# Attention stage of an encoder block: scores ahead of the inverse transform, head normalisation in three rounds, scores on 64-row halves

## What was changed

The scores of items 0 and 1 are issued ahead of the inverse transform, and those of later items in pairs, on the two 64-row halves of an unpadded `qT`, map c into bank 4 + c. The router bias and the modulation columns move into and ahead of the loop, and VectorE's work on the hyena output goes behind the first softmax difference. The normalisation of the first four heads is dealt out behind j = 5 and j = 6, its scaling before the copy of j = 7.

```diff
+            def scores(m):
+                if m:
+                    pe.wait_ge(S["s_sb"], 2 * m)
+                for j in (2 * m, 2 * m + 1):
+                    t, h = j // HEADS, j % HEADS
+                    for c in range(2):
+                        half = slice(64 * c, 64 * c + 64)
+                        last = mm(bank(4 + c, 256, (j % 2) * 256), qT[half, h, t * P:(t + 1) * P], kT[half, h, :],
+                                  start=True, stop=True)
+                    last.then_inc(S["s_ps"], 1)
+
             pe.wait_ge(S["Y_rdy"], 2)
+            pe.wait_ge(S["u_sb"], 10)
+            scores(0)
             pe.wait_ge(S["inv_in"], 16)
...
-                for c in range(2):
-                    last = mm(bank(4 + j % 2, 256, c * 256), qm[:, h, c, t * P:(t + 1) * P], kT[:, h, :],
-                              start=True, stop=True)
...
-            scores(0)
-            scores(1)
-
-            pe.wait_ge(S["u_sb"], 14)
-            pe.wait_ge(S["ada1_sb"], 1)
-            ada_cols(1, 0).then_inc(S["mc_ps"], 1)
-            pe.wait_ge(S["ada2_sb"], 2)
-            ada_cols(2, 1).then_inc(S["mc_ps"], 1)
-
-            pe.wait_ge(S["mc_sb"], 3)
...
+            def router_bias():
+                pe.wait_ge(S["mc_sb"], 3)
+                pe.wait_ge(S["wr_in"], 16)
...
+            pe.wait_ge(S["u_sb"], 14)
             attention_gate(0)
-            pe.wait_ge(S["yhy_rdy"], 1)
+            pe.wait_ge(S["ada1_sb"], 1)
+            ada_cols(1, 1).then_inc(S["mc_ps"], 1)
+            pe.wait_ge(S["ada2_sb"], 2)
+            ada_cols(2, 2).then_inc(S["mc_ps"], 1)
+            pe.wait_ge(S["v_sb"], 2)
             for j in range(2 * HEADS + 1):
                 if j < 2 * HEADS:
                     weights_T(j)
-                    if j + 2 < 2 * HEADS:
-                        scores(j + 2)
+                    if j % 2 == 0 and j + 2 < 2 * HEADS:
+                        scores(j // 2 + 1)
+                if j == 1:
+                    pe.wait_ge(S["yhy_rdy"], 1)
                 if j >= 1:
                     values(j - 1)
+                if j == 1:
+                    router_bias()
                 if j + 1 < KD:
                     attention_gate(j + 1)
...
-                        for r in range(2):
-                            last = A(qm[64 * r:64 * r + 64, h, r, :], src[64 * r:64 * r + 64, :], ACT.Identity,
-                                     bias=col(C_BQ + h, 64 * r, 64 * r + 64))
+                        last = A(qT[:, h, :], src, ACT.Identity, bias=col(C_BQ + h))
...
             logits(0)
-            for j in range(2 * HEADS):
+            logits(1)
+            difference(0)
+
+            v.wait_ge(S["yT_ps"], 1)
...
+            ada_columns(1, 1)
+            ada_columns(2, 2)
+
+            turned(0)
+            for j in range(1, 2 * HEADS):
                 if j + 1 < 2 * HEADS:
                     logits(j + 1)
                 difference(j)
+                if j == 7:
+                    head_scale(0)
                 turned(j)
-                if j == 5:
-                    head_norm(0)
+                if j == 1:
...
+                    v.wait_ge(S["rb_ps"], 1)
...
+                elif j == 5:
+                    head_squares(0)
+                    rstd_start(ors, oss, P)
+                    rstd_round(ors)
+                elif j == 6:
+                    rstd_round(ors)
+                    rstd_round(ors)
             head_turned(0)
-            head_norm(1)
+            head_squares(1)
+            rstd(ors, oss, P)
+            head_scale(1)
             head_turned(1)
```

More of the change, by code:

```diff
@@ L167, in build @@
         inv = at("inv").rearrange("p (f t) -> p f t", f=4)
-        qm = at("qm").rearrange("p (h c t) -> p h c t", h=HEADS, c=2)
+        qT = at("qm", 0, 1024).rearrange("p (h t) -> p h t", h=HEADS)
         kT = at("kt").rearrange("p (h t) -> p h t", h=HEADS)
@@ L254, in build @@
             gub_in bd_in fg_in out_done res_ps bd_sb
-            prm_zero qm_zero pad_zero prmT_ps prmT_sb sig_c silu_c
+            prm_zero  pad_zero prmT_ps prmT_sb sig_c silu_c
             f1_ps f2_ps f3_ps f4_ps ang_1 ang_2 ang_3 hid_1 hid_2 hid_3 filt_sb
@@ L480, in _ @@
             pool.wait_ge(S["filt_sb"], TT)
-            nc.gpsimd.memset(at("qm"), 0.0).then_inc(S["qm_zero"], 1)
             pool.wait_ge(S["kB_ps"], 2)
@@ L636, in _ @@
             last.then_inc(S["yT_ps"], 1)
[L639 to L642, removed]
-                for c in range(2):
-                    last = mm(bank(4 + j % 2, 256, c * 256), qm[:, h, c, t * P:(t + 1) * P], kT[:, h, :],
-                              start=True, stop=True)
-                last.then_inc(S["s_ps"], 1)
             def weights_T(j):
@@ L662, in values @@
                 last.then_inc(S["o_ps"], 1)
-            pe.wait_ge(S["u_sb"], 10)
-            pe.wait_ge(S["v_sb"], 2)
-            scores(0)
-            scores(1)
-            pe.wait_ge(S["u_sb"], 14)
-            pe.wait_ge(S["ada1_sb"], 1)
-            ada_cols(1, 0).then_inc(S["mc_ps"], 1)
-            pe.wait_ge(S["ada2_sb"], 2)
-            ada_cols(2, 1).then_inc(S["mc_ps"], 1)
-            pe.wait_ge(S["mc_sb"], 3)
[L677 to L681, removed]
             def attention_gate(i):
@@ L687, in attention_gate @@
                     if m == 1:
+                        pe.wait_ge(S["mc_sb"], 3)
+                    elif m == 2:
                         pe.wait_ge(S["rb_sb"], 1)
@@ L697, in attention_gate @@
                     last.then_inc(S["u_ps"], 1)
-            attention_gate(0)
-            pe.wait_ge(S["yhy_rdy"], 1)
+            def router_bias():
+                pe.wait_ge(S["mc_sb"], 3)
+                pe.wait_ge(S["wr_in"], 16)
+                for k in range(KD):
+                    last = mm(bank(2, E), modc[:, 1, 2 + k // 4, k % 4:k % 4 + 1].to_broadcast([P, P]), wr[:, k, :],
+                              start=(k == 0), stop=(k == KD - 1))
+                last.then_inc(S["rb_ps"], 1)
+            pe.wait_ge(S["u_sb"], 14)
+            attention_gate(0)
+            pe.wait_ge(S["ada1_sb"], 1)
[3 more added lines that the diff above has]
+            pe.wait_ge(S["v_sb"], 2)
             for j in range(2 * HEADS + 1):
@@ L1042, in evacuate @@
                 last.then_inc(S["u_sb"], 1)
-            act.wait_ge(S["qm_zero"], 1)
             act.wait_ge(S["pad_zero"], 2)
@@ L1076, in _ @@
                     act.wait_ge(S["u_ps"], 17 + m)
+                    if m == 0:
+                        act.wait_ge(S["yhy_rdy"], 1)
                     for c in range(2):
@@ L1173, in _, with rstd_start, rstd_round, rstd @@
             step = Steps(v, S["dve_step"])
-            def rstd(dst, src, n, done=None):
+            def rstd_start(dst, src, n):
+                w = dst.shape[1]
+                m = nwt[:, 0:w]
+                step(V.tensor_scalar(m, src, 1.0 / n, EPS, ALU.mult, ALU.add))
+                step(V.tensor_scalar(dst.bitcast(I32), m.bitcast(I32), -0.5, float(0x5F3759DF), ALU.mult, ALU.add))
+            def rstd_round(dst, done=None):
                 w = dst.shape[1]
                 m, t = nwt[:, 0:w], nwt[:, 4:4 + w]
[L1179 to L1187, removed]
-                    last.then_inc(done, 1)
+                step(V.scalar_tensor_tensor(t, dst, -0.5, dst, ALU.mult, ALU.mult))
+                step(V.tensor_tensor(t, t, m, ALU.mult))
+                last = V.scalar_tensor_tensor(dst, t, 1.5, dst, ALU.add, ALU.mult)
+                if done is None:
+                    step(last)
+                else:
+                    last.then_inc(done, 1)
+            def rstd(dst, src, n, done=None):
+                rstd_start(dst, src, n)
+                rstd_round(dst)
+                rstd_round(dst)
+                rstd_round(dst, done)
             v.wait_ge(S["prmT_ps"], 1)
@@ L1328, in _ @@
                 sig(v, V.tensor_tensor(Y[:, 2 + f, :], t0, t1, ALU.add), "Y_rdy", f + 1)
[L1330 to L1342, removed]
             v.wait_ge(S["lam_e"], 1)
@@ L1352, in logits @@
                 s = sc[j % 2]
-                v.wait_ge(S["s_ps"], j + 1)
+                v.wait_ge(S["s_ps"], 2 * (j // 2) + 2)
                 d = dist[:, t, :].unsqueeze(1).to_broadcast([P, 2, L])
-                sig(v, V.scalar_tensor_tensor(s, d, -8.0 * SLOPES[h], ps[:, 4 + j % 2, :].rearrange("p (c k) -> p c k", c=2),
+                sig(v, V.scalar_tensor_tensor(s, d, -8.0 * SLOPES[h], ps[:, 4:6, (j % 2) * 256:(j % 2) * 256 + 256],
                                               ALU.mult, ALU.add), "s_sb", j + 1)
@@ L1378, in turned, with head_squares, head_scale @@
                     .then_inc(S["aT_sb"], 1)
-            def head_norm(t):
+            def head_squares(t):
                 v.wait_ge(S["o_sq"], t + 1)
                 step(V.tensor_reduce(oss, at("bv").rearrange("p (h e) -> p h e", h=HEADS), AX.X, ALU.add))
-                rstd(ors, oss, P)
+            def head_scale(t):
                 if t:
@@ L1396, in _ @@
```

(28 more changed lines are left out.)

## The computation

```python
y = jnp.fft.irfft(vf * kf[None], n=2 * L, axis=1)[:, :L]          # hyena: y + v * d_skip, times x0
...
s = jnp.einsum('bqhcd,bkhcd->bhcqk', q_blk, kf) * scale            # c = 0, 1; d = 64
s = s - slopes[None, :, None, None, None] * dist[None, None, None]
p = jax.nn.softmax(s, axis=-1)
a = p[:, :, 0] - lam * p[:, :, 1]
return jnp.einsum('bhqk,bkhe->bqhe', a, vf)
...
out = rms_norm(out, subln_g) * (1.0 - lam_init)
...
merged = gts[:, :, 0] * (y_hy @ w_hy_out[l]) + gts[:, :, 1] * (y_at @ w_attn_out[l])
x = x + gate1 * (merged @ w_mix_out[l])
h = rms_norm(x, norm_ffn_g[l]) * (1.0 + scale2) + shift2
x = x + gate2 * moe_ffn(h, ...)                                    # top 4 of 32 experts
```

## Where the time went without the edit

| | |
|---|---|
| median of the timed runs | 1241.71 us |
| profiled execution, its own time | 1238.74 us |
| span of its trace | 1236.8 us |
| mean granted TensorE clock | 0.991 |
| TensorE products busy | 1132.6 us (92% of the span) |
| VectorE busy | 417.3 us (34%) |
| ScalarE busy | 155.0 us (13%) |
| read from HBM | 463.77 MB, 376 GB/s over the span |

### Its profile

The page is one execution under the profiler, slowest core; times in us unless marked ns, Lnnn a source line. Parts: engine busy times, 40 slices in busy tenths (PEclk is TensorE's granted clock), DMA queues, the critical chain, the costliest instruction groups (busy, mean ns, idle before and its releaser), DMA issues.

```text
span 1236.8 us, 13207 instructions
## 1 busy us (share of the span) xinstructions
PE 1132.6 (92%) x5377; PEld 525.0 (42%) x5377; DVE 417.3 (34%) x923; ACT 155.0 (13%) x336; POOL 2.4 (0%) x8
## 2 busy tenths in 40 slices
PE   3999999999999999999999999898989898889985
PEld 1588678866333333333333343333333333232322
DVE  3568236516513132331313142231313131313133
ACT  1112123403010101101010110101010101010102
POOL 0000000000000000000000000000000000000000
PEclk9999999998899999999999999999999999999999
DMA  9997941365899999999999999999999999999992
GB/s 341 367 398 308 392 153 69 136 252 228 326 424 430 428 427 428 428 426 429 427 428 428 427 429 426 429 428 427 430 427 428 428 427 428 427 427 430 426 425 119
DMA packets 49054, 465.59 MB, mean 376 GB/s; under 512 B 5466, under 2 KB 6220, under 8 KB 21100
## 3 DMA queue, kind: packets, MB, share of 16 engines
q1 hardware_dynamic: 45592, 461.09, 89.5%
q10 hardware_dynamic: 3412, 3.74, 1.0%
HBM read 463.77 MB, written 1.05 MB: 376 GB/s over the span
## 4 chain that ended last, share of the span: by engine, by line
PE 64%; DMA 27%; DVE 3%; ACT 3%; issue 1%; SPq 0%; ACTq 0%; DVEq 0%
DMA arena<-in_w_gate_up 27%; PE ps L842 20%; PE ps L860 14%; PE ps L599 8%; PE ps L823 5%; PE ps L722 2%; PE ps L744 2%; PE ps L869 2%; PE ps L694 2%; ACT arena L1137 2%; PE ps L831 1%; PE ps L593 1%; ACT arena L1130 1%; PE ps L562 1%; PE ps L877 1%
## 5 line engine op out<-in xcount | busy, mean ns | idle before, releaser
L842 PE MATMUL ps<-arena 128*64 128x512 f32 x2048 | 453.9, 597 | 25.7 <-DMA arena<-in_w_gate_up 25.7
L842 PEld LDWEIGHTS ps<-arena 128*64 128x64 f32 x2048 | 142.2, 137 | 335.3 <-issue 281.9
L860 PE MATMUL ps<-arena 128*64 128x512 f32 x1024 | 229.7, 601 | 11.0 <-ACT arena L1130 11.0
L1510 DVE TENSOR_SCALAR arena<-ps 128x512 f32<-128x512 f32 x32 | 22.1, 692 | 456.0 <-PE ps L842 456.0
L860 PEld LDWEIGHTS ps<-arena 128*64 128x64 f32 x1024 | 71.3, 138 | 147.7 <-issue 132.9
L1126 ACT ACTIVATE arena<-arena 128x512 f32<-128x512 f32 x32 | 20.1, 629 | 747.2 <-DVE arena L1510 747.2
L599 PE MATMUL ps<-arena 128*128 128x256 f32 x448 | 97.7, 379 | 0.0
L599 PEld LDWEIGHTS ps<-arena 128*128 128x128 f32 x448 | 84.9, 190 | 14.0 <-issue 2.5
L1549 DVE TENSOR_TENSOR arena<-ps,arena 64x512 f32<-64x512 f32 x64 | 44.1, 689 | 131.9 <-PE ps L860 131.5
L823 PEld LDWEIGHTS ps<-arena 128*128 128x128 f32 x512 | 58.4, 192 | 13.0 <-issue 13.0
L823 PE MATMUL ps<-arena 128*128 128x128 f32 x512 | 61.4, 278 | 0.0
(11 more groups left out here) (240 smaller groups left out, 616.0 us busy)
## 6 DMA issues: line engine op xcount, KB each, us to landing
arena<-in_w_gate_up SPq DMA_DIRECT2D x128, 2048.0 KB, 36.6
arena<-in_w_down SPq DMA_DIRECT2D x62, 2048.0 KB, 35.8
arena<-in_w_ada SPq DMA_DIRECT2D x12, 2048.0 KB, 17.6
arena<-in_w_in SPq DMA_DIRECT2D x10, 2048.0 KB, 16.4
arena<-in_w_mix_out SPq DMA_DIRECT2D x2, 2048.0 KB, 9.2
arena<-in_w_down SPq DMA_DIRECT2D x4, 1024.0 KB, 21.3
arena<-in_w_hy_out SPq DMA_DIRECT2D x1, 2048.0 KB, 14.9
arena<-in_w_attn_out SPq DMA_DIRECT2D x1, 2048.0 KB, 19.6
```

The lines of the kernel that those rows point to most:

```text
L842: last = mm(ps[64 * h:64 * h + 64, 4 + b, :], hTp[:, k, s * 64:(s + 1) * 64], w[:, o:o + 512], start=False, stop=(k == KD - 1))
L860: last = mm(ps[64 * h:64 * h + 64, 6, :], lhs, rows[:, qq * D + h * 512:qq * D + (h + 1) * 512], start=(q == 0), stop=(q == 7))
```

## Measured

Faster: a run takes 0.62% less time than it did.

The changed kernel takes 1231.94 us (median of 5 runs, 1231.25 to 1233.75) against 1239.51 us for the kernel before beside it (5 runs, 1237.48 to 1242.09): 7.57 us less, a ratio of 0.9938 with a 95% interval of 0.9921 to 0.9956. The profiled execution took 1231.44 us, its trace spans 1229.2 us (before 1238.74 and 1236.8).

What follows compares the result with a forecast made beforehand. TensorE was taken to set the order, its savings moving the weight stream and the end. Waits 3.6 us plus halved scores 3.5 us gave 7.1 us, cut to 6.5 us for doubt: 1235.2 us, range 1231 to 1239.5.

Steps and rivals of the forecast that it cites:

- The waits: Three TensorE waits, before the router bias and the first and last weight transpositions, 5.3 us together; 3.6 us net gain claimed.
- the halved scores: Attention scores as 64-row halves into different banks, two overlapping: 3.5 us saved of 6.9 us for eight items.
- 0.6 us taken off the sum for doubt: The terms summed to 7.1 us; 6.5 us was forecast because the halving of the scores was not certain.
- the weight stream starts earlier: MoE weights stream at 427 GB/s only after about 336 us, gated by buffers; TensorE savings move start and end.
- the third: TensorE's wait of 2.01 us at the last weight transposition, where head normalisation delays logits(7); 1.3 us of it kept.
- the 32-row products: L831's eight 32-row products, 0.13 us each against 0.217 us on 128 rows at L842, suggesting row groups run at once.
- The way to a slower kernel: Low clock from 300 to 340 us: four more slow L860 groups there lose 12 us, about 1247 us; slower 0.05.

## Afterwards

### Why the prediction was right, and where a step was mis-sized

The direction and the path of the gain were right, and its size was near: 6.5 us were forecast and 7.57 us measured. Two terms of the sum were off, in opposite ways. The waits gave 4.53 us and not 3.6, the halved scores 1.88 us and not 3.5; that 0.9 us too little and 1.6 us too much, with 0.6 us taken off the sum for doubt, leave 6.41 us in the trace beside the 6.5 us is luck.

**Main cause.** The attention stage gives 6.41 of the 7.6 us by which the two traces differ: from the end of the projections to the first head transposition TensorE took 55.85 us before and 49.44 us after, at full granted clock in both traces. Three steps make it up. The new order alone (first scores ahead of the inverse transform, later ones in pairs, router bias inside the loop) took the stretch to 53.16 us (2.69 us). Order and dealing of the normalisation together, with scores still over 128 rows, took it to 51.32 us (another 1.84 us). The half-row scores gave the last 1.88 us. The steps follow on each other, so they add up to the whole by construction; what checks them is that the dealing, put alone into the kernel before, also gained 1.84 us.

**The gain reaches the end.** The prediction said that the weight stream starts earlier by what TensorE saves and that the end moves with it. From the second expert's first product to the end, the kernels before and after and six variants of them took 897.6 to 898.3 us, though that product started anywhere from 331.2 us (changed kernel) to 339.0 us (before). In that stretch DMA is busy 0.98 of the time at 417 GB/s before and after: it is a block of fixed length that slides with its start. Short bursts at the full rate come earlier than the prediction read: 431 GB/s from 290 to 300 us in the kernel before.

**The waits.** The prediction took 5.3 us of waits, let the first two go, kept 1.3 us of the third and added 0.4 us, because VectorE waits inside round 1 for the router bias: 3.6 us net. Both early waits went, and the third, which stands at the seventh of eight transpositions and not at the last, kept 1.08 us. Of the 0.4 us about half came: in the chain of waits the third transposition took 0.44 us, where one whose operand is ready takes 0.22 us. Order and dealing together gave 4.53 us, so this term was too small by 0.9 us: the waits that went are 4.26 us, and the router bias, no longer behind a wait, took 1.71 us in the chain instead of 1.99 us. The 1.3 us came near 1.08 us by two effects of which the prediction had one. The dealing alone brought the wait from 2.01 to 0.22 us; the pairing of the scores, for which the prediction had no term, takes 0.87 us of TensorE's work from in front of it and so puts as much waiting back. What hides the first softmax is the place of the first scores: with these behind the transform again and all else as changed, TensorE waited 1.89 us more, products behind that wait lost 3.31 us to a low clock, and the kernel took 1236.82 us.

**The step that failed: "Halved, the scores save 3.5 us".** The halves do overlap as the prediction argued from the 32-row products: with every half-row product issued twice, the eight additional records of a group (the scores of two items) took 0.87 us, 0.109 us each, against 0.216 us on 128 rows. But entering and leaving the half-row form costs 0.19 us each way, and with four groups that is 4 x 0.38 = 1.5 of the 3.5 us. Measured by putting the scores back on 128 rows, the saving is 1.88 us. The prediction had no term for the switch. The trace shows it: the weight loads stand still for 0.17 or 0.33 us on entering the 64-row form and for 0.33 us on leaving it. The Trainium skill, "TensorEngine Tiling (Array Packing)", section "Tiling Modes", says that changing the tiling mode, and not just the tile, drains the engine; this case's trace agrees, with those gaps of 0.17 and 0.33 us and 0.19 us of net cost each way.

**The absolute time.** 1235.2 us were forecast, 3.3 us above the measured median. Of that 1.1 us is gain that was not forecast; 2.2 us come from the base, the median of three runs (1241.71 us), while five runs of the kernel before gave 1239.51 us and 31 later ones 1239.09 us.

**The clock.** The way to a slower kernel did not come: from 300 to 340 us the granted clock was 0.91 after and 0.87 before. In the profiled pair the part from the first head transposition to the second expert was 1.3 us shorter, of which the first expert's down projection gives 1.28 us (8.72 us after, 10.00 us before). That part has the same code in all eight kernels and took 107.0 to 110.0 us, so those 1.3 us aren't shown to be the change's. Whether low-clock stretches also become rarer over many executions, and so explain the measured gain beyond 6.4 us, stays open. The mean clock of each timed run is a hint: it was 0.989 or less in 13 of 31 later runs of the kernel before, in none of the ten runs with order and dealing but scores over 128 rows, and in none of the five of the changed kernel; five runs are too few to show it.

### What to carry to other kernels

Read what a change is worth from the stretch of the trace that it touches, and then check that the stretch behind it slides as a block: here two marks in the trace gave 6.41 us, where the times of single runs spread by some microseconds. Look at the granted clock inside the stretch first: where it fell, the stretch grew by 1.5 or 3.3 us that aren't the edit's own. When you pack products on part of the array's rows, group them: each entry and exit had a fixed price of 0.19 us here, so four products per group kept 56% of the halving (1.06 + 0.19 us against 1.73 us). Eight would keep more, an estimate from the group issued twice: 1.93 + 0.19 us against 3.46 us is 77%. Work dealt out between an engine's deadlines is worth just what leaves the span ahead of the deadline that is missed, here two rounds and a scaling, 1.8 us. And work moved away from in front of a wait gains nothing there: the wait behind it grew by the 0.87 us of scores that were moved.

### What the runs showed of the hardware

Behind some waits of TensorE the granted clock was low, and behind others as long it was not. After a wait of 2.87 us at the seventh transposition it was 0.50 with half-row scores and 1.00 with scores over 128 rows, with the same products before and behind the wait but for that form. After one of 1.89 us, with the first scores behind the transform, it was 0.64 and 0.63 in the two stretches that follow, while two waits of about 2 us in the kernel before left it at 1.00. After the wait of 1.27 us ahead of the router bias it was 1.00 in the kernel before and 0.69 with the dealing alone. Behind the wait of 2.87 us the products took 1.5 us longer at the low clock, behind that of 1.89 us 3.3 us. What decides it no run here shows. The Trainium skill, "TensorE: Matmul & The Clock Gate", Part 1, describes a gate between a half and a full clock rate that goes by how busy the engine has been; the traces agree with the two levels (0.50 and 1.00).

The part of the kernel from the first head transposition to the second expert, with the same code in all eight kernels, varied by 3 us. Its largest variation is in eight products of the router stage, which took 3.52 us with the clock at 1.00 and 6.17 us at 0.61, as these lines of two variants show (chain of waits, then granted clock by stretch): first the kernel with the half-row scores issued twice, then the one with the first scores behind the transform.

```profile
287.82 3.52 PE ps L805 x8
```

```profile
287.80:291.60 3.80, 3.80 (x14) 1.88 (x13) 2.80 (x12) 1.31 (x2) 0.00 (x0) 1.00 1.01 427
```

```profile
290.88 6.17 PE ps L804 x8
```

```profile
290.80:297.50 6.70, 6.70 (x16) 3.12 (x15) 2.78 (x12) 1.51 (x2) 0.00 (x0) 0.61 1.01 430
```
